# The sample's K·Q products on GpSimd instead of VectorE, in a hybrid decoder layer on eight cores

**Profile.** How to read it: one execution, slowest core, us unless ns; L and a number is a source line. 1 busy time by engine, 2 the same in 40 slices (tenths; PEclk the granted TensorE clock), 3 DMA queues, 4 the chain that set the end, 5 groups by cost and what they waited for, 6 DMA issues and landing times.

```text
span 991.8 us, 25236 instructions; the slowest of 8 cores (976.2 to 991.8 us)
## 1 busy us (share of the span) xinstructions
PE 822.2 (83%) x8860; PEld 478.0 (48%) x8860; DVE 625.3 (63%) x1282; ACT 610.7 (62%) x993; POOL 51.8 (5%) x80
## 2 busy tenths in 40 slices
PE   2896999669989789798798899999898887869864
PEld 1663656435646447466374464544453433424322
DVE  0232465565875777677656465567666787787686
ACT  1463568547767666576767777867766446556652
POOL 2000000102000110010000000000000000000000
PEclk9998999979999989799799999999999789979888
DMA  9998264667784786765453415617342656642443
GB/s 159 181 192 186 70 130 77 108 133 128 163 167 86 142 138 133 171 124 123 96 144 99 104 53 102 221 62 217 98 145 96 176 114 154 132 153 81 136 153 126
DMA packets 137431, 130.81 MB, mean 132 GB/s; under 512 B 61036, under 2 KB 117756, under 8 KB 135388
## 3 DMA queue, kind: packets, MB, share of 16 engines
q1 hardware_dynamic: 106396, 104.12, 37.8%
q0 software_dynamic: 30912, 25.07, 19.3%
HBM read 115.61 MB, written 37.83 MB: 155 GB/s over the span
## 4 chain that ended last, share of the span: by engine, by line
PE 52%; DMA 14%; DVE 11%; issue 11%; ACT 8%; SPq 2%; DVEq 0%; ACTq 0%; POOL 0%; POOLq 0%
PE ps L920 18%; PE ps L932 11%; PE ps L927 8%; PE scores L956 5%; PE ps L990 4%; DMA arena<-c_ktab 4%; DMA xT_sb<-xT 3%; DMA arena<-ca 3%; PE ps L1004 3%; DMA t_v<-arena 2%; ACT arena L1140 2%; DVE arena L1534 2%; SPq L1739 1%; DVE arena L1447 1%; PE ps L813 1%
## 5 line engine op out<-in xcount | busy, mean ns | idle before, releaser
L920 PE MATMUL ps<-xT_sb,arena 128*128 128x512 bf16 x1024 | 263.2, 406 | 39.3 <-DMA xT_sb<-xT 18.2
L1140 ACT ACTIVATE arena<-scores 128x1024 bf16<-128x1024 f32 (+1 forms) x236 | 237.5, 1016 | 44.1 <-PE scores L956 43.2
L1447 DVE TENSOR_TENSOR arena<-arena 128x1024 bf16<-128x1024 bf16 (+1 forms) x236 | 159.6, 682 | 69.6 <-ACT arena L1140 68.4
L920 PEld LDWEIGHTS ps<-xT_sb,arena 128*128 128x128 bf16 x1024 | 97.6, 102 | 163.6 <-issue 75.8
L932 PE MATMUL ps<-arena,xT_sb 128*128 128x128 bf16 x2560 | 159.3, 222 | 8.1 <-DMA arena<-wA 3.2
L932 PEld LDWEIGHTS ps<-arena,xT_sb 128*128 128x128 bf16 x2560 | 147.7, 99 | 18.8 <-issue 16.3
L927 PE MATMUL ps<-arena 128*128 128x512 bf16 x512 | 125.7, 398 | 29.0 <-DVE arena L1506 18.2
L990 PE MATMUL ps<-arena 128*64 128x128 bf16 (+1 forms) x1616 | 102.3, 244 | 20.1 <-DVE arena L1447 10.5
L956 PE MATMUL scores<-arena 64*128 64x128 bf16 (+1 forms) x1616 | 109.9, 253 | 8.5 <-ACT arena L1140 6.2
L1129 ACT COPY arena<-ps 128x512 f32<-128x512 f32 x64 | 37.6, 587 | 127.4 <-PE ps L920 124.8
L1004 PE MATMUL ps<-arena 128*64 128x256 bf16 (+2 forms) x904 | 96.4, 290 | 7.4 <-DVE arena L1464 2.8
(11 more groups left out here) (153 smaller groups left out, 840.4 us busy)
## 6 DMA issues: line engine op xcount, KB each, us to landing
arena<-ca SPq DMA_DIRECT2D x48, 256.0 KB, 5.6
arena<-x SPq DMA_DIRECT2D x21, 512.0 KB, 5.5
y<-arena SPq DMA_DIRECT2D x21, 512.0 KB, 3.2
arena<-c_CS SPq DMA_DIRECT2D x16, 512.0 KB, 8.4
xT_sb<-xT POOLq DMA_DIRECT2D x8, 1024.0 KB, 14.6
pkva<-arena SPq DMA_DIRECT2D x32, 256.0 KB, 4.3
arena<-t_v SPq DMA_DIRECT2D x15, 512.0 KB, 5.8
arena<-ca POOLq DMA_DIRECT2D x48, 128.0 KB, 6.2
```

What stands on the lines that cost most here:

```text
L920: mm = e.matmul(bank[:, :], lhsT=w[:, kc, c:c + 128], rhs=rhs, start=(kc == 0), stop=(kc == 7))
L1140: e.activation(out=pT[i % 3][:, :, lo:], in_=scores[i % 2][:, :, lo:], func=AF.Exp, scale=0.125).then_inc(m_ex.sem, 1)
L1447: e.tensor_tensor(out=p, in0=p, in1=m, op=ALU.mult).then_inc(m_mk.sem, 1)
```

**Old kernel.**

| | before |
|---|---|
| median of 3 runs | 993.29 us (991.59 to 1002.72) |
| profiled execution's own time | 993.37 us |
| its span, slowest core (5) | 991.8 us; eight cores 976.2 to 991.8 us |
| busy, share of the span | TensorE 83%, VectorE 63%, ScalarE 62%, GpSimd 5% |
| 160 to 480 us (items of A): busy TensorE / VectorE / ScalarE | 267.64 / 219.06 / 204.97 of 320 us |
| 780 to 892 us (items of B): busy TensorE / VectorE / ScalarE | 89.09 / 84.19 / 58.89 of 112 us |
| GpSimd's issue of one V load (L1579) | 757 ns mean, 48 of them, in threes |
| chain that ended last, by engine | TensorE 52%, DMA 14%, VectorE 11%, issue 11%, ScalarE 8% |

**Reference program.**

```python
DILATED_CONFIGS = ((128, 1), (512, 4), (2048, 16)); BAND = 128; HEAD_DIM = 64

def _strided_partial(q, kv_all, buf_len, dilation):      # one sample token reads rows at distance 0, d, ..., BAND*d
    j = jnp.arange(BAND + 1)
    idx = buf_len + jnp.arange(t)[:, None] - dilation * j[None, :]
    kv = kv_all[:, jnp.clip(idx, 0)].astype(jnp.float32)
    k = kv[:, :, :, 0]
    v = kv[:, :, :, 1]
    sc = jnp.einsum('nqhgd,nqkhd->nqhgk', q.astype(jnp.float32), k) * (HEAD_DIM ** -0.5)
    ...
    p = jnp.exp(sc - m[..., None])
    den = p.sum(-1)
    o = jnp.einsum('nqhgk,nqkhd->nqhgd', p, v)
    return m, den, o

def _sample_layer(x, kv_a_cache, kv_b_cache, w_in, sinks, w_o, ln_g, ln_b):
    ...
    parts = [_strided_partial(qa[:, :, :, None], all_a, buf_a, d) for _, d in DILATED_CONFIGS]
    oa = _merge(parts)
    ob = _merge([_strided_partial(qbg, all_b, buf_b, 1)], sink)
    y = _output(x, oa, ob, ga, gb, w_o, ln_g, ln_b)
```

**Change tried.** The 64 products move from VectorE to GpSimd, which signals each on a new semaphore; VectorE waits for it and sums. GpSimd does a step's products after its weight loads and before its V loads. The waits for K and Q rows move along, and the Q and K loads that waited for VectorE's products now wait for GpSimd's.

```diff
--- before.py
+++ after.py
@@ -439,6 +439,7 @@
     m_tq = tally("s_q_rows_out", 16)
     m_so = tally("s_kv_rows_out", 16)
     m_sd = tally("s_dve")
+    m_sp = tally("s_products")
     m_sa = tally("s_act")
 
     m_masks = tally("masks_in", 16)
@@ -648,7 +649,7 @@
             m_sd.add((w, 0))
             m_sd.add((w, 1))
         if kind in ("item", "itemB"):
-            m_sd.add((w, 0))
+            m_sp.add(w)
             m_sd.add((w, 1))
         if kind == "fu":
             m_sd.add((w, 0))
@@ -1390,25 +1391,17 @@
                                 op0=ALU.mult).then_inc(m_sd.sem, 1)
         elif kind == "item":
             g, d = n // 3, n % 3
-            k, q = sk[n % 3], sq[g % 2]
-            e.wait_ge(m_sk[n % 3].sem, m_sk[n % 3].at[n])
-            if d == 0:
-                e.wait_ge(m_sq[g % 2].sem, m_sq[g % 2].at[g])
-                if g >= 2:
-                    e.wait_ge(m_sa.sem, m_sa.at[(("ex", g - 2), 0)])
-            e.tensor_tensor(out=k, in0=q, in1=k, op=ALU.mult).then_inc(m_sd.sem, 1)
-            e.wait_ge(m_sd.sem, at[(w, 0)])
+            k = sk[n % 3]
+            if d == 0 and g >= 2:
+                e.wait_ge(m_sa.sem, m_sa.at[(("ex", g - 2), 0)])
+            e.wait_ge(m_sp.sem, m_sp.at[w])
             e.tensor_reduce(out=s24[g % 2][:, 8 * d:8 * d + 8], in_=k.rearrange("p n (h d) -> p (n h) d", h=2), axis=AX.X, op=ALU.add).then_inc(m_sd.sem, 1)
         elif kind == "itemB":
             g, i = n // 4, n % 4
-            k, q = skB[g % 2], sqB[n % 2]
-            e.wait_ge(m_sqb[n % 2].sem, m_sqb[n % 2].at[n])
-            if i == 0:
-                e.wait_ge(m_skb[g % 2].sem, m_skb[g % 2].at[g])
-                if g >= 2:
-                    e.wait_ge(m_sa.sem, m_sa.at[(("exB", g - 2), 0)])
-            e.tensor_tensor(out=q, in0=q, in1=k, op=ALU.mult).then_inc(m_sd.sem, 1)
-            e.wait_ge(m_sd.sem, at[(w, 0)])
+            q = sqB[n % 2]
+            if i == 0 and g >= 2:
+                e.wait_ge(m_sa.sem, m_sa.at[(("exB", g - 2), 0)])
+            e.wait_ge(m_sp.sem, m_sp.at[w])
             e.tensor_reduce(out=s32[g % 2][:, 8 * i:8 * i + 8], in_=q.rearrange("p n (h d) -> p (n h) d", h=2), axis=AX.X, op=ALU.add).then_inc(m_sd.sem, 1)
         elif kind == "fu":
             e.wait_ge(m_sd.sem, at[(LASTSP if n == "A" else ("SPB", 0, 3, 0), 1)])
@@ -1560,6 +1553,22 @@
             e.wait_ge(m_f.sem, m_f.at[(("A", 3, 7, 1), "u")])
             e.dma_start(out=wo, in_=d_wo.rearrange("p (k f) -> p k f", k=8)).then_inc(m_wo.sem, 16)
 
+    def pool_product(e, w):
+
+        kind, n = w
+        if kind == "item":
+            g = n // 3
+            e.wait_ge(m_sk[n % 3].sem, m_sk[n % 3].at[n])
+            if n % 3 == 0:
+                e.wait_ge(m_sq[g % 2].sem, m_sq[g % 2].at[g])
+            e.tensor_tensor(out=sk[n % 3], in0=sq[g % 2], in1=sk[n % 3], op=ALU.mult).then_inc(m_sp.sem, 1)
+        else:
+            g = n // 4
+            e.wait_ge(m_sqb[n % 2].sem, m_sqb[n % 2].at[n])
+            if n % 4 == 0:
+                e.wait_ge(m_skb[g % 2].sem, m_skb[g % 2].at[g])
+            e.tensor_tensor(out=sqB[n % 2], in0=sqB[n % 2], in1=skB[g % 2], op=ALU.mult).then_inc(m_sp.sem, 1)
+
     def pool_piece(e, w):
 
         kind, g = w[0], w[-1]
@@ -1603,6 +1612,9 @@
         e.dma_start(out=wA[1], in_=d_wA[1].rearrange("p (k f) -> p k f", k=8)).then_inc(m_wA[1].sem, 16)
         for i in range(NV):
             pool_weights(e, i)
+            for w in pieces(i):
+                if w[0] in ("item", "itemB"):
+                    pool_product(e, w)
             for w in pieces(i):
                 pool_piece(e, w)
 
@@ -1734,7 +1746,7 @@
             if n % 4 == 0:
                 e.wait_ge(m_tq.sem, m_tq.at[n // 4])
             if n >= 2:
-                e.wait_ge(m_sd.sem, m_sd.at[(("item", 3 * n - 4), 0)])
+                e.wait_ge(m_sp.sem, m_sp.at[("item", 3 * n - 4)])
             src = t_q[0, n // 4, 4 * (n % 4):4 * (n % 4) + 4, :].rearrange("n c -> (n c)").partition_broadcast(128)
             e.dma_start(out=sq[n % 2].rearrange("p n c -> p (n c)"), in_=src).then_inc(m_sq[n % 2].sem, 16)
         elif kind == "constB":
@@ -1743,7 +1755,7 @@
             e.dma_start(out=css["B"][0:NS, :], in_=dc["cs_s"][:, :]).then_inc(m_sct["B"].sem, 16)
         elif kind == "kB":
             if n >= 2:
-                e.wait_ge(m_sd.sem, m_sd.at[(("itemB", 4 * n - 5), 0)])
+                e.wait_ge(m_sp.sem, m_sp.at[("itemB", 4 * n - 5)])
             elif n == 0:
                 e.wait_ge(m_un.sem, m_un.at[("BG", 3, 3, 0)])
             e.dma_start(out=skB[n % 2], in_=d_cb[4 * n:4 * n + 4, :, 0:128].rearrange("n k c -> k n c")).then_inc(m_skb[n % 2].sem, 16)
```

**Forecast.** The prediction took TensorE to bound the kernel over most of the span. Gross gain about 8 us, less 1 to 2 us for late sums and K tiles and about 1 us for engine disturbance, gave 987.5 us, range 979 to 998.

**Outcome.** Change in run time: +0.78%.

| | before | changed |
|---|---|---|
| median | 994.92 us (22 runs) | 1002.85 us (22 runs) |
| ratio to before | | 1.0078, 95% interval 1.0051 to 1.0105: slower by 0.8% |
| profiled execution's own time | 993.37 us | 998.53 us |
| span, mean of its eight cores (slowest) | 984.2 us (991.8) | 990.0 us (997.0) |
| VectorE busy, mean of eight cores | 625.1 us | 625.0 us |

The medians are of all runs; the ratios, and the mean spans that are given over several runs, leave out the executions in which one die ran at a lower clock (2 of 22 of the changed kernel). The four stretches are read in the profiled execution from the first and last start of the sums on each core and averaged over the eight. A's stretch grew by 10.9 us, B's shrank by 4.4 us. The profiled execution of the changed kernel is one of its shorter ones: over 20 runs the mean span of the cores is 992.8 us, not 990.0.

What follows compares the result with a forecast made beforehand.

Steps and rivals of the forecast that it cites:

- the two engines disturbing each other: VectorE and GpSimd running side by side: about 1 us taken back from the gross gain.
- the way to a slower kernel: GpSimd products hold up two-input VectorE operations: 45 us of VectorE lost, end about 1,000 us; slower by over 1%: 0.12.
- What was removed, in mixer B: 16 products between 780 and 892 us, on the path ahead of the layer norm: 5 to 6 us gain.
- What was removed, in mixer A: 48 products between 160 and 480 us, only a few on the path: 2 to 3 us gain.
- Late sums: Mixer A: GpSimd waits for PV matmuls and issues V loads before the next product; with late K tiles, 1 to 2 us lost.

**Why the prediction was wrong.**

It forecast 987.5 us, a gain of about 6 us, with a range of 979 to 998. Measured was a loss of 0.8% (ratio 1.0078, 1.0051 to 1.0105), 1002.85 us against 994.92.

**The main cause.** While GpSimd multiplies, with two tiles read from SBUF, VectorE's operations with two SBUF operands are held up: the mask multiply went from 686 to 752 ns on average and up to 4.4 us beside three products in a row. That gave back 41.9 us of VectorE's time (625.0 us busy against 583.1 with GpSimd as busy but reading nothing) of the 43.7 us that were taken away. With GpSimd's products replaced by clears that only write, and last longer (1.6 us against 1.3), the kernel took 0.9881 (0.9786 to 0.9977) of the time before, and with 15/16 of each product left out 0.9842. So what costs the difference to 1.0078, and 17.6 us of mean span (972.4 to 990.0 us), is GpSimd's reading for the length of a full product, not its being busy nor the sums' waiting for it.

**The step that failed.** The prediction took "about 1 us" for the two engines disturbing each other. It is 41.9 us of VectorE and 17.6 us of the span. The prediction had worked out the same thing as the way to a slower kernel, 45 us of VectorE with an end near 1,000 us, and given slower by over 1% a chance of 0.12. The Trainium skill, on the page "SBUF — State Buffer", section "Who interferes with whom", says that a VectorE instruction with two SBUF inputs contends with a GpSimd instruction that reads SBUF, and not with one that only writes. The trace agrees on both: 752 ns on average in the kernel with products, 687 ns in the one with clears, 686 before. The page's rule was weighed as a rival where it should have been a term of the sum.

**What was removed, in mixer B.** Foreseen: 5 to 6 us, since the products stand ahead of the layer norm on VectorE. Measured: the stretch of B's items 106.3 to 101.9 us with the whole change, but only to 103.9 us with B's products alone on GpSimd, where the kernel took 0.9962 (0.9926 to 0.9998) of the time before. Right in kind and too large; with clears in place of products B's stretch is 100.2 us, 6.1 us less than before. The prediction took the products off the path for good. On six of the eight cores the path went over, at least once, to a load of Q rows and GpSimd's product behind it (on the slowest core these have 23.2% and 4.3% of the chain from 780 to 892 us). On the two cores where it did so three times, B's stretch was no shorter than before.

**What was removed, in mixer A.** Foreseen: 2 to 3 us. With the clears A's stretch fell from 311.9 to 304.5 us, so the gain that was there is 7.4 us: undersized. The prediction read it from two of TensorE's waits, for the mask multiply and for the sample's exponentials, and took the waits for VectorE to be few. They are 26.4 us of TensorE's 48.0 us of idle time in this stretch before. With the clears the two waits fell only from 16.3 to 15.3 us together (mean of the cores), and all waits for VectorE stayed (27.7 us), so the gain did not come by the path that was named; by which it came stays open. With the products it rose to 322.8 us: the reading costs 18.3 us in A and 1.7 us in B.

**Late sums.** Foreseen: 1 to 2 us lost, because the products wait in GpSimd's queue. VectorE did wait for GpSimd, 19.4 us on the slowest core, but a step of 1.6 us and one of 0.36 us ahead of the sums gave the same stretch of A, 304.5 and 304.9 us: they cost nothing measurable there. The kernel with the clears has the same order in GpSimd's queue and lost nothing by it, so what the queue costs comes through the hold-ups. Its wait for the sample's PV product and the V loads let products pile up; they then ran in twos and threes, some of them just as the next mask multiply came. With those V loads six steps later (from the third group on) the kernel took 1.0003 of the time before, not 1.0078, and operations of VectorE lengthened by over 2.2 us went from 3.0 to 0.4 a core between 150 and 500 us. How much of this is the bursts and how much the later loads was not separated.

**Why an even trade is a loss.** VectorE is exactly as busy as before, and the kernel is slower. Taking 43.7 us away was worth 11.8 us of mean span (984.2 to 972.4), giving 41.9 us back cost 17.6. A product stood at the end of VectorE's step, behind the mask multiply. A hold-up falls on whatever runs beside GpSimd: 19.7 us of it, in the mean of the cores, on the mask multiply, for which TensorE's PV product waits, the rest on other operations. In A's stretch TensorE waited 38.4 us for VectorE, before 26.4 and with the clears 27.7. Only 2.4 of the 12 us more are waits for the mask multiply; the rest stand at other operations of VectorE, the most at the addition of the sample's PV sums (2.1 to 6.0 us). The TensorE clock granted in this stretch went from 0.923 to 0.915 of full speed, with the clears it was 0.929; what share of the time it has, and whether it follows from the waits, was not separated. That the place is the reason for the difference was argued from this and not tried by itself.

**What to carry to other kernels.**

Before moving an elementwise operation from VectorE to GpSimd, count the VectorE operations beside it that have two operands in SBUF: here their hold-ups gave back 41.9 of 43.7 us. Moving only mixer B's products, where the reading cost 1.7 us of the stretch, was a small gain (0.9962), and GpSimd instructions that only write held nothing up (0.9881, with the products left out). In a queue that runs in order, keep waits that belong to other work from piling up GpSimd's reads: with those waits and the loads behind them moved later, the same products cost 1.0003 in place of 1.0078.

**What the runs showed of the hardware.**

- A product of two 128x512 f32 tiles takes GpSimd 1.25 us at its shortest, 1.3 to 1.4 us on average and up to 2.3 us; VectorE 0.68 us. The Trainium skill's "GPSIMD Engine Reference", section "Elementwise — side-by-side cycle accounting", has a ratio of 1.96 for a longer tile; 1316 against 684 ns here is 1.92.
- A held operation of VectorE is not let in between products that run back to back: it ended 0.56 us after the third (313.45 against 312.89).
- Held up were operations with two SBUF operands (on the slowest cores the mask multiply 686 to 752 ns, a multiply of 128x512 f32, L1461, 681 to 977, even 128x64 ones at 273 ns in place of 218). Not held up were the same multiply or add with one operand in PSUM (690 ns) and the sum over one operand (677 ns). One with a single SBUF operand was longer too, the cast of 128x512 f32 to bf16 (L1285, in the mean of the eight cores 585 ns in place of 436); with the clears it was 452, and why it lengthens was not tried.
- Six V loads issued in a row took 15.0 us in the median to land on the slowest core with the loads moved later (204 to 208 us), but also 14.0 us on the slowest core of the kernel before (175 to 179 us), where the median of all 48 is 6.2. So it was not slower loads but mainly their late start that kept TensorE waiting for V rows, 21.6 us in one piece.
